# The scan's product of masked decays and inputs as three f16 terms, with the next chunk's differences formed in mid panel

**Trace summary.** The page is one execution under the profiler, slowest core; times in us unless marked ns, Lnnn a source line. Parts: engine busy times, 40 slices in busy tenths (PEclk is TensorE's granted clock), DMA queues, the critical chain, the costliest instruction groups (busy, mean ns, idle before and its releaser), DMA issues. The chain is left out here.

```text
span 1886.7 us, 29241 instructions
## 1 busy us (share of the span) xinstructions
PE 1850.2 (98%) x11480; PEld 1036.3 (55%) x11480; DVE 1283.7 (68%) x1667; ACT 1045.9 (55%) x2012; POOL 367.1 (19%) x240
## 2 busy tenths in 40 slices
PE   7999999999999999999999999999999999999998
PEld 4446765444565565556454466554446555555663
DVE  6777556778737777567567865657876468875763
ACT  5784454456435766555368645544564356765541
POOL 0322021211312332110003230111122232321100
PEclk9999999999999999999999999999999999999999
DMA  6225334367434555444324352344674355554441
GB/s 194 90 89 158 100 107 140 101 157 168 134 107 137 153 148 144 118 135 134 118 68 134 89 164 85 105 148 115 144 182 123 111 149 133 138 140 114 157 145 45
DMA packets 316402, 241.55 MB, mean 128 GB/s; under 512 B 138512, under 2 KB 303338, under 8 KB 316266
## 3 DMA queue, kind: packets, MB, share of 16 engines
q1 hardware_dynamic: 316266, 239.69, 44.3%
HBM read 187.15 MB, written 4.26 MB: 101 GB/s over the span
## 5 line engine op out<-in xcount | busy, mean ns | idle before, releaser
L719 PE MATMUL PS<-hT,wsp 128*128 128x512 f16 (+3 forms) x4680 | 992.5, 370 | 10.4 <-DVE wsp L1624 9.3
L719 PEld LDWEIGHTS PS<-hT,wsp 128*128 128x128 f16 x4680 | 449.5, 98 | 512.6 <-DVE wsp L1624 12.6
L1624 DVE SCALAR_TENSOR_TENSOR wsp<-stage,wsp 128x2048 f16<-128x2048 f32 (+2 forms) x184 | 357.1, 1945 | 72.1 <-ACT wsp L1191 49.7
L719 PE MATMUL PS<-ys,wsp 128*128 128x512 f16 x1536 | 341.4, 379 | 0.0
L1191 ACT ACTIVATE wsp<-stage 128x2048 f16<-128x2048 f32 x124 | 235.7, 1900 | 20.0 <-PE PS L719 16.9
L719 PEld LDWEIGHTS PS<-ys,wsp 128*128 128x128 f16 x1536 | 149.2, 98 | 173.6 <-issue 3.4
L719 PE MATMUL PS<-wsp,hT 128*128 128x256 f16 x1728 | 193.2, 273 | 0.0
L719 PEld LDWEIGHTS PS<-wsp,hT 128*128 128x128 f16 x1728 | 168.5, 98 | 22.8 <-issue 2.3
L2123 POOL TENSOR_TENSOR X<-X,K 128x1024 f32<-128x1024 f32 x26 | 62.9, 2418 | 413.6 <-DMA X<-X 413.6
L1280 ACT ACTIVATE X<-PS 128x512 f32<-128x512 f32 (+1 forms) x88 | 50.7, 592 | 124.1 <-PE PS L719 92.9
L1627 DVE TENSOR_TENSOR Y<-Y 128x512 f32<-128x512 f32 (+6 forms) x106 | 77.0, 751 | 55.6 <-ACT Y L1341 35.6
(11 more groups left out here) (214 smaller groups left out, 2254.0 us busy)
## 6 DMA issues: line engine op xcount, KB each, us to landing
stage<-w_in SPq DMA_DIRECT2D x120, 1024.0 KB, 5.3
stage<-w_branch SPq DMA_DIRECT2D x32, 1024.0 KB, 5.4
X<-X SPq DMA_DIRECT2D x120, 128.0 KB, 2.4
X<-w_out SPq DMA_DIRECT2D x8, 1024.0 KB, 5.4
xres<-x SPq DMA_DIRECT2D x8, 512.0 KB, 5.8
Y<-sums SPq DMA_DIRECT2D x8, 512.0 KB, 5.9
M<-sums SPq DMA_DIRECT2D x8, 512.0 KB, 5.9
Y<-T SPq DMA_DIRECT2D x32, 128.0 KB, 2.6
```

Of the source, the lines that this page charges most:

```text
L719: return pe.matmul(o, a, b, start=start, stop=stop, skip_group_check=True)
L1624: return dve.scalar_tensor_tensor(out=o, in0=a, scalar=c, in1=b, op0=op0, op1=op1)
```

**Old kernel.**

| | before |
|---|---|
| time, median of 3 runs | 1889.06 us (1887.46 to 1891.34) |
| the profiled execution: its time, its span | 1888.52 us, 1886.7 us |
| TensorE busy | 1850.2 us, 98% of the span |
| VectorE busy | 1283.7 us, 68% |
| ScalarE busy | 1045.9 us, 55% |
| GpSimd busy | 367.1 us, 19% |
| TensorE clock granted, mean of the span | 0.998 of full speed |

**Computes.**

```python
cs = jnp.cumsum(dt * a, axis=2)
xdt = xs * dt[..., None]
seg = cs_t[..., :, None] - cs_t[..., None, :]
decay = jnp.exp(jnp.where(causal, seg, -jnp.inf))
cb = jnp.einsum('bclgn,bcsgn->bcgls', cm, bm)
y_intra = jnp.einsum('bcgjls,bcsgjp->bclgjp', cb[:, :, :, None] * decay, xdt)
...
y_inter = jnp.einsum('bclgn,bcgjpn,bclgj->bclgjp', cm, prev, jnp.exp(cs))
y = y_intra + y_inter + d_skip.astype(f32).reshape(SSD_GROUPS, hg)[..., None] * xs
```

**Change tried.** The masked decays (`est`) and the inputs (`xdt`) get high halves from ScalarE and low halves from VectorE, once for each chunk, after the next panel's weight split. TensorE multiplies high by high, high by low and low by high, in f16, in place of one f32 product for each head, and waits for both low halves. The call of `falls` for the next chunk goes from the end of the panel to its middle, after the tile in the first half of the panel has been evicted.

```diff
+        estH = ys[:, 1, 1024:2048].bitcast(F16).rearrange("p (h j l) -> p h j l", h=2, j=8)
+        xdtH = ys[:, 1, 3072:3584].bitcast(F16).rearrange("p (h j n) -> p h j n", h=2, j=8)
...
-                        pe.wait_ge(s["ssd_mt"], at("ssd_mt", q + 1, layer))
+                        pe.wait_ge(s["est_lo"], at("est_lo", q + 1, layer))
+                        pe.wait_ge(s["xdt_lo"], at("xdt_lo", q + 1, layer))
                         pe.wait_ge(s["ssd_x"], at("ssd_x", q + 1, layer))
                         for j in range(8):
-                            mm(PS[:, 4, HD * j:HD * j + HD], est[:, j, :], xdt[:, j, :], True, True)
+                            o = PS[:, 4, HD * j:HD * j + HD]
+                            mm(o, estH[:, 0, j, :], xdtH[:, 0, j, :], True, False)
+                            mm(o, estH[:, 0, j, :], xdtH[:, 1, j, :], False, False)
+                            mm(o, estH[:, 1, j, :], xdtH[:, 0, j, :], False, True)
...
+                def chunk_hi(p):
+
+                    if p in SSD_SLOT:
+                        q = SSD_SLOT.index(p)
+                        act.wait_ge(s["pool_chain"], at("pool_chain", q + 1, layer))
+                        copy(xdtH[:, 0], xdt).then_inc(s["xdt_hi"], 1)
+                        if q == 0:
+                            act.wait_ge(s["lru_y"], at("lru_y", 8, layer))
+                        act.wait_ge(s["ssd_mt"], at("ssd_mt", q + 1, layer))
+                        copy(estH[:, 0], est).then_inc(s["est_hi"], 1)
...
                     if p in SSD_SLOT and SSD_SLOT.index(p) % 4 > 0:
                         g, c = divmod(SSD_SLOT.index(p), 4)
                         square(g, c - 1)
+                    if p in SSD_SLOT[:-1]:
+                        falls(SSD_SLOT.index(p) + 1)
...
                 def after(p):
                     if p + 1 == SSD_SLOT[0]:
                         falls(0)
-                    if p in SSD_SLOT[:-1]:
-                        falls(SSD_SLOT.index(p) + 1)
...
                     if p in OUT_SPLIT_IN:
                         out_hi(OUT_SPLIT_IN[p])
+                    chunk_hi(p)
                     before(p)
...
+                def chunk_lo(p):
+
+                    if p in SSD_SLOT:
+                        q = SSD_SLOT.index(p)
+                        dve.wait_ge(s["xdt_hi"], at("xdt_hi", q + 1, layer))
+                        tt(xdtH[:, 1], xdt, xdtH[:, 0], ALU.subtract).then_inc(s["xdt_lo"], 1)
+                        dve.wait_ge(s["est_hi"], at("est_hi", q + 1, layer))
+                        tt(estH[:, 1], est, estH[:, 0], ALU.subtract).then_inc(s["est_lo"], 1)
...
                     if p in OUT_SPLIT_IN:
                         out_lo(OUT_SPLIT_IN[p])
+                    chunk_lo(p)
                     scans(p)
```

More of the change, by code:

```diff
@@ L133 @@
     "rope_stack": 704, "rows_in": 16, "second_in": 16, "sp_exp": 1, "sp_in": 1, "norm_in": 32, "yb_in": 64, "ssd_exp": 8, "ssd_g": 8,
-    "ssd_mt": 8, "ssd_norm": 2, "ssd_out": 8, "ssd_read": 8, "ssd_ss": 2, "ssd_st": 6, "ssd_fall": 8, "ssd_x": 8,
+    "ssd_mt": 8, "est_hi": 8, "est_lo": 8, "xdt_hi": 8, "xdt_lo": 8, "ssd_norm": 2, "ssd_out": 8, "ssd_read": 8, "ssd_ss": 2, "ssd_st": 6, "ssd_fall": 8, "ssd_x": 8,
     "ssd_y": 8, "step_in": 16, "sw_hi": 8, "sw_lo": 8, "sw_turned": 128, "vc_hi": 2, "sw_e": 8, "sw_m": 8, "sw_n": 8, "sw_o": 8, "sw_s": 8,
@@ L404, in program @@
                  "xt_done", "xt_read", "rope_dma", "rope_sin", "rope_done", "rope_hi", "rope_lo", "rope_stack",
-                 "ssd_x", "ssd_g", "ssd_exp", "ssd_mt", "ssd_y", "ssd_read", "ssd_out", "ssd_st",
+                 "ssd_x", "ssd_g", "ssd_exp", "ssd_mt", "est_hi", "est_lo", "xdt_hi", "xdt_lo", "ssd_y", "ssd_read", "ssd_out", "ssd_st",
                  "ssd_ss", "ssd_norm", "norm_in", "yb_hi", "yb_lo", "yb_in", "sw_vE", "sw_s", "sw_m", "sw_e", "sw_n", "sw_hi",
```

**Predicted.** The prediction took TensorE to bound the kernel in the scan's eight panels of each layer. Waits of 12.8 us less 16.8 saved on products gave -4 us: 1885 us, range 1877 to 1894.

**Effect.** Change in run time: +0.6%.

| | before | after |
|---|---|---|
| time, median | 1888.26 us (4 runs, 1886.15 to 1891.34) | 1898.45 us (4 runs, 1898.12 to 1901.43) |
| ratio, 95% interval | | 1.006 (1.0048 to 1.0072) |
| the profiled execution: its time, its span | 1888.52, 1886.7 us | 1901.43, 1899.6 us |
| TensorE clock granted, mean of the span | 0.998 | 0.994 |
| TensorE's waits for the low halves in the scan | none | 17.7 us |

The change made the kernel 0.6% slower, 10.2 us by the medians. The profiled execution after is the longest of its four, so the two traces differ by 12.9 us, 2.7 us more than the medians.

A forecast was written before the change was run, and what follows sets the result against it.

The forecast's parts named there:

- What the product saves: Scan product of each chunk: 24 narrow f16 products at 28 ns, 0.68 us for 1.73; 1.05 less, 16.8 for 16 chunks.
- the rival forecast: Scan product: weight loads hold narrow f16 products at some 60 ns, saving 0.3 us a chunk; +8, 1897 us; slower had 0.21.
- The order of the chain: Scan panels: with the differences (2.43 us) out of the panel's head, exponential, masking and low half start that much earlier.
- The wait in the first chunk: Chunk 0 of each layer: subtractions end at 233.0, TensorE is ready at 229.95; a wait of 3.0 us.
- The waits in the other chunks: TensorE before the product: 0.7 to 0.8 us in chunks 3, 4, 6; 0.5 in 1, 2; none in 5, 7.
- The sum: Whole kernel: waits of 6.4 us a layer, 12.8 in all, less 16.8 of product savings, -4 us.

**Why the prediction was wrong.**

The main cause: the splits delay the scan's product by more than its f16 form saves, 20.1 us against 16.3, and slow what follows by 3.4 more. Of this, the largest part that the forecast had not priced is a collision between GpSimd and VectorE in four of eight chunks of each layer; the next is the lowered TensorE clock after the wait in each layer's first chunk. With GpSimd's multiplies moved away from VectorE's splits the kernel took 1885.94 us in place of 1898.45; with the first chunk left in f32, 1890.66; with both, 1879.81, faster than before by 0.42% (0.27 to 0.56).

- **What the product saves** was forecast at 1.05 us a chunk, 1.73 down to 0.68. It measured 1.02, with 24 narrow f16 products in 0.71 us, 30 ns each. This step held, and the rival forecast, in which weight loads hold each product at some 60 ns, did not come. There is some luck in the size: it was taken from products of 16 columns, while the trace before has 24 f16 products of this very shape in another mixer, from 397.86 to 398.79, at 39 ns each, which would have given 0.8.
- **The order of the chain** held. The differences of cumulative sums, formed in the middle of the panel before, let the exponential start 0.56 us into chunk 3's panel, in place of 3.14, and VectorE's low halves are what TensorE waits for.
- **The wait in the first chunk** was forecast at 3.0 us and measured 2.9 to the product. But it was priced as idle time alone. After the 2.74 us without work TensorE's clock fell to 0.50, its 1.2 GHz level, and the next products took 1.76 and 3.20 us in place of 1.08 and 2.13: 1.7 us more a layer, 3.4 in all. With the first chunk left in f32 its panel took 14.22 us in place of 17.81. The Trainium skill, on the page "TensorE: Matmul & The Clock Gate", section "HAM oscillation — how this bites in real kernels", tells of the same thing in another kernel: there TensorE's waits for transfers, some 3 to 5 us each, let the clock drop, and the work behind each wait starts cold. The trace agrees in the drop, to 0.59 and 0.50, and differs in two things: 2.74 us of waiting were enough, and the first 0.75 us of work behind the wait still had 1.00.
- **The waits in the other chunks** are where the sum failed most. They were worked out by taking VectorE's durations from the trace before (1.23, 2.29) and sliding them 2.43 us forward. Those durations had been measured where GpSimd was already done: before, its last multiply ended at 269.26 and VectorE's masking began at 269.56. Moved to the panel's head, the masking, the weight split and the subtractions fell on GpSimd's three multiplies. In chunk 3 the two engines alternate: VectorE's split took 2.68 us for 2.29, its two subtractions 2.66 for 1.82, GpSimd's multiplies 2.02 and 3.09 for 1.04. So chunks 2, 3 and 6 lost 1.6 us ahead of the product where 0.5 to 0.8 had been forecast, and chunk 7 1.6 where none had; chunks 1, 4 and 5, where GpSimd's multiplies did not fall on the weight split, lost 0.2, 0.4 and nothing. With GpSimd's multiplies moved away, the same chain delayed the product by 0.3 to 0.4 us in chunks 2, 3 and 6 and not at all in chunk 7: less than the forecast had for the chain by itself. That the move of the differences brought this about is read from the rows; the move was not run by itself. In all, the delays are 10.1 us a layer against 6.4 forecast.
- The Trainium skill, on the page "SBUF — State Buffer", section "Who interferes with whom", says that a VectorE instruction with two SBUF inputs contends with a GpSimd instruction that reads SBUF, that the port they share is an exclusive lock, and that the order of issue decides which of them blocks. The rows of chunk 3 agree within 0.15 us: the split that started at 273.13 had 0.39 us over its own 2.29, up to 273.52, and GpSimd's multiply ended at 273.66 (271.64 + 2.02); GpSimd's next one ended at 276.71, so that its own 1.04 us began at 275.67, within 0.15 us of the split's end at 275.81.
- **The sum** was 12.8 of waits less 16.8 of product, -4 us. By the two traces it is 20.1 of waits, less 16.3, plus 3.4 of clock: +7.2 us (7.5 by the panels' starts). The forecast's rival had +8, 1897 us, by products that save little; that this lies near the 1898 measured is luck, as the products saved what was forecast.
- **Outside the scan** the forecast had no term. The two traces differ by 12.9 us, so 5.4 of it lie there. With TensorE's products matched one by one, as much as 5.5 lies in the differential attention, and the other differences nearly cancel: TensorE's wait for GpSimd grew from 1.05 to 2.36 us in layer 0 and from 1.52 to 2.37 in layer 1, and behind both the clock fell (0.57 in the 1.6 us behind the first). In layer 0 the kernels with the first chunk in f32, with GpSimd's multiplies moved, and with both waited 2.37, 2.34 and 2.07 us there, and their clock stayed at 1.00. No run tells what lengthened the wait, and why the clock fell in one and not in another stays open.

The wait in layer 0, before, after, and with the first chunk left in f32 (one line of each trace):

```profile
655.95 1.09 PE L1035 MATMUL PS<-K,Y 128*128 128x128 f32 x8 [1.05 <-POOL Y L2123]
...
661.33 1.81 PE L1042 MATMUL PS<-K,Y 128*128 128x128 f32 x8 [2.36 <-POOL Y L2152]
...
657.14 1.09 PE L1048 MATMUL PS<-K,Y 128*128 128x128 f32 x8 [2.37 <-POOL Y L2158]
```

**What to carry to other kernels.**

A duration read from a trace holds for the neighbours it had there: before sliding a VectorE chain forward, look at what GpSimd does in the new place, and count two-input instructions of both as serial. A wait of the busiest engine is priced with what its clock does behind it, so one long wait can cost more than several short ones of the same sum: here 2.74 us cost 1.7 us more behind it, and waits of 1.44 to 1.48 us nothing. Splitting a product where its operands are the last link of a chain pays only in those places where the chain has slack; here that was seven of eight chunks, once the chain was cleared.

**What was not expected of the hardware.**

GpSimd's multiply of 512 columns took 1.04 us alone and up to 3.09 us beside VectorE's two-input instructions, while ScalarE's copies beside the same VectorE split (chunk 0, split 2.29 us) slowed nothing. A wait of 2.74 us on TensorE was followed by a mean granted clock of 0.62 from 234.60 to 239.14, with stretches of 0.50, and the waits of 1.44 to 1.48 us in chunks 2, 3, 6 and 7 left no panel longer than the wait and the product account for. In between, the same wait came out both ways. In the five traces, past the program's first 20 us, the clock fell behind all nine waits of 2.73 to 2.85 us, behind six of the nineteen of 2.07 to 2.37 us, and behind none of those of 1.43 to 1.88 us.
